# Two weight blocks of the last expert parked in idle buffers, softmax scaling moved into the turn of the probabilities, and two reorderings

### What does this kernel compute?

```python
def reference(x, p, ...):
    for i in range(DEPTH):                       # DEPTH = 2
        if i == N_A_LAYERS:                      # once, ahead of layer 1
            k_sh, v_sh = jnp.split(rmsnorm(x, kv_norm) @ w_kv, 2, axis=-1)
        h = rmsnorm(x, norm_mix[i])
        mix = hgrn2_mixer(...) @ a_w_o[i]  if i < N_A_LAYERS  else  chunk_attention(...) @ b_w_o[j]
        x = x + mix
        x = x + hier_moe(rmsnorm(x, norm_ffn[i]), ...)
        x = x + (p[i] @ ple_w_proj[i]) * jax.nn.sigmoid(rmsnorm(x, norm_ple[i]) @ ple_w_gate[i])
    return rmsnorm(x, final_norm)

# one expert: D_MODEL = 1024, D_EXPERT = 512, three weight blocks of 2 MB each
hid = silu(xb @ w_gate[e]) * (xb @ w_up[e]);  y = hid @ w_down[e]
# one head of attention: 16 heads of 64
w = jax.nn.softmax(where(valid, q @ k.T * ATTN_SCALE + bias, NEG_INF));  o = w @ v
```

### Which lines change?

The change has four parts.

- A new buffer `parked` of two blocks lies over hT_hi, hT_lo and w_hi. The gate and up blocks (21 and 22 of the last body) of expert 31 are loaded into it right behind slot 6 and ahead of slot 4; the loop's last body leaves these two out, and TensorE reads them from there.
- GpSimd makes, for each head and each half of the tokens, the identity scaled by the reciprocals (`diag`), and TensorE turns the probabilities by a product with it. ScalarE's `weigh` falls away.
- In the attention the last heads of the first half are turned inside the projection of the second half's values, parts of the output product stand between the heads of the second half, and VectorE's splits stand elsewhere.
- All four parts of the embedding's projection stand ahead of the ranks; ScalarE scales hn[:, 1] later and takes its first embedding result earlier.

```diff
+PARKED = (BODY_BLOCKS - 3, BODY_BLOCKS - 2)
+PARKED_SLOTS = tuple(k % RING for k in PARKED)
...
+        parked = nc.alloc_sbuf_tensor_at("parked", [P, 2, SLOT], F32, offset=parked_at)
+        diag = [hn_flat[:, D + 256 * h:D + 256 * h + 256].rearrange("p (t q) -> p t q", t=NT) for h in range(2)]
...
+            def load_parked(layer):
+                for n, w in enumerate((moe_w_gate, moe_w_up)):
+                    sp.dma_start(parked[:, n], w[layer][EXPERTS - 1].rearrange("(p c) n -> p (c n)",
+                                                                               c=NC)).then_inc(parked_in[layer], 16)
...
                         load_expert(layer, 0, slot)
+                        if slot == W_LO_SLOT:
+                            load_parked(layer)
...
                     for k in range(BODY_BLOCKS - RING):
+                        if k + RING in PARKED:
+                            continue
                         wait_read(layer, r * EXPERTS + (EXPERTS - BODY_E), k)
                         load_expert(layer, BODIES - 1, k + RING)
...
+            for n in range(B_HEADS):
+                pool.wait_ge(rec_ready, n + 1)
+                if n >= 2:
+                    pool.wait_ge(pT_ps, n - 1)
+                for t in range(NT):
+                    last = pool.tensor_scalar(diag[n % 2][:, t], ident[:], s_rec[:, n, t:t + 1], None, ALU.mult)
+                last.then_inc(diag_ready, 1)
...
-                act.wait_ge(rstd_ready, stage + 1)
-                act.activation(hn[:, 1], hn[:, 1], ACT.Copy, scale=rstd[:, 1:2]).then_inc(normed_1, 1)
+                act.activation(spare[:, 7 + layer:8 + layer], ones[:, 0:1], ACT.Exp)
+                projected(layer, 0, 0)
...
-                projected(layer, 0, 0)
+                projected(layer, 0, 1)
                 act.wait_ge(dif_ready[layer], 2)
                 act.activation(top_x, top_d, ACT.Exp).then_inc(rexp_done[layer], 1)
-                projected(layer, 0, 1)
+                act.activation(hn[:, 1], hn[:, 1], ACT.Copy, scale=rstd[:, 1:2]).then_inc(normed_1, 1)
...
-                exps(first)
-                exps(first + 1)
-                weigh(first)
-                for n in range(first + 1, end):
-                    weigh(n)
-                    if n + 1 < end:
-                        exps(n + 1)
+                for n in range(first, end):
+                    exps(n)
...
                     turned(n)
+                    if n == HALF_B:
+                        split_first_half()
                     if n == first + 4:
                         attended(2 * h)
+                    if n == end - 1:
+                        low(dve, ("b", 8 + h), range(5))
                 attended(2 * h + 1)
-                if h == 0:
-                    low(dve, ("b", 8))
...
-            low(dve, ("b", 9))
+                low(dve, ("b", 8 + h), range(5, PIECES))
...
                 embedding(0, 0)
                 embedding(0, 1)
+                embedding(1, 0)
+                embedding(1, 1)
 
                 pe.wait_ge(chosen_ready[layer], 1)
...
-                embedding(1, 0)
-                embedding(1, 1)
...
-                    here(s_gate, k_of[s_gate])
-                    here(s_up, k_of[s_up])
+                    both = ring[:, s_gate:s_gate + 2]
+                    if k_of[s_gate] in resident:
+                        both = parked
+                        pe.wait_ge(parked_in[layer], r * 32 + 32)
+                    else:
+                        here(s_gate, k_of[s_gate])
+                        here(s_up, k_of[s_up])
...
-                pe.wait_ge(weighed, n + 1)
+                pe.wait_ge(diag_ready, n + 1)
...
-                for m in range(3):
+                for m, t in enumerate((1, 1, 0)):
                     to = P * ((m + 1) % 3)
-                    last = pe.transpose(pb[:, 2, to:to + P], probs[n % 2][:, P * m:P * m + P], ident[:])
+                    last = pe.matmul(pb[:, 2, to:to + P], probs[n % 2][:, P * m:P * m + P], diag[n % 2][:, t],
+                                     start=True, stop=True)
...
+            def last_values(n):
+                if n == HALF_B - 2:
+                    pe.wait_ge(s_ready, 8)
+                    project_qkv(5, free_none, lambda c: last_pair(n, c, (1, 2, 4)))
+            def first_mixed(n):
+                u = {2: (0, 1), 4: (2, 3), 6: (4, 5)}.get(n, ())
+                if u:
+                    add_mixed("b", 8, 2, u)
+                if n == HALF_B - 2:
+                    turn_probs(HALF_B + n)
+                    p_v(HALF_B + n - 2)
+                    add_mixed("b", 8, 2, (6, 7))
+                    turn_probs(HALF_B + n + 1)
```

More of the change, by code:

```diff
@@ L131, in build @@
         qT_lo = nc.alloc_sbuf_tensor_at("qT_lo", [P, NC, SEQ], F32R, offset=xs_at)
+        parked_at = -(-nc.sbuf_base // 32) * 32
         hT_hi = sb("hT_hi", [P, NC, SEQ], F32R)
@@ L155, in build @@
         ms_0 = sb("ms_0", [P, NT])
-        spare = sb("spare", [P, 7])
+        spare = sb("spare", [P, 9])
         ms = sb("ms", [P, NT])
@@ L249, in build @@
         moe_freed = sems("moe_freed")
+        parked_in = sems("parked_in")
         out_done = sem("out_done")
@@ L292, in build @@
         injected = sem("injected")
-        rec_ready, weighed = sem("rec_ready"), sem("weighed")
+        rec_ready, diag_ready = sem("rec_ready"), sem("diag_ready")
         pre_ready, fin_0, fin_1 = sem("pre_ready"), sem("fin_0"), sem("fin_1")
@@ L468, in after_experts @@
                     if j < DENSE_RING:
-                        wait_read(layer, more * EXPERTS + (EXPERTS - BODY_E), BODY_BLOCKS - RING + place[phase, j][0])
+                        s = place[phase, j][0]
+                        wait_read(layer, more * EXPERTS + (EXPERTS - BODY_E),
+                                  max(k for k in range(BODY_BLOCKS) if k % RING == s and k not in PARKED))
                     else:
@@ L860, in _ @@
             softmaxes(1)
+            high(act, ("b", 9), range(5))
             act.wait_ge(oa_ps, 4)
             load_p(1)
-            high(act, ("b", 9), range(PIECES))
+            high(act, ("b", 9), range(5, PIECES))
             moe(1)
@@ L1209, in attended, with split_first_half @@
                     dve.tensor_tensor(lo, bank, hi.bitcast(F32), ALU.subtract).then_inc(ot_ready, 1)
+            def split_first_half():
+                dve.wait_ge(qkv_ps, 12)
+                dve.wait_ge(oa_ready, 2)
+                for c in (slice(0, 2), slice(2, 4)):
+                    step.link(dve.tensor_copy(hT_hi[:, c], oT[:, c]))
+                    dve.tensor_tensor(hT_lo[:, c], oT[:, c], hT_hi[:, c].bitcast(F32),
+                                      ALU.subtract).then_inc(ot_ready, 1)
             dve.wait_ge(late_in, 32)
@@ L1505, in moe, with experts @@
                 with pe.Fori(0, rounds) as r:
-                    with pe.Fori(0, BODIES) as i:
-                        it = r * BODIES + i
+                    with pe.Fori(0, BODIES - 1) as i:
                         for b in range(BATCHES):
-                            experts(layer, it, b)
-                return rounds
-            def experts(layer, it, b):
+                            experts(layer, r, i, b, ())
+                    for b in range(BATCHES):
+                        experts(layer, r, BODIES - 1, b, PARKED)
+                return rounds
+            def experts(layer, r, i, b, resident):
+                it = r * BODIES + i
+                in_body = 16 * BODY_BLOCKS // RING
                 def here(slot, k):
-                    pe.wait_ge(moe_landed[layer][slot], it * (16 * BODY_BLOCKS // RING) + 16 * (k // RING + 1))
+                    in_round = BODIES * in_body - (16 if slot in PARKED_SLOTS else 0)
+                    pe.wait_ge(moe_landed[layer][slot], r * in_round + i * in_body + 16 * (k // RING + 1))
                 pe.wait_ge(pick_ready[layer], it * BATCHES + (b + 1))
@@ L1546, in experts @@
                             last = pe.matmul(pb[SLOTS * g:SLOTS * g + SLOTS, 2, 0:256],
-                                             xg[:, c, at:at + SLOTS], ring[:, s_gate:s_gate + 2, cut:cut + P],
+                                             xg[:, c, at:at + SLOTS], both[:, :, cut:cut + P],
                                              start=c == 0, stop=c == NC - 1, tile_position=(0, SLOTS * g))
@@ L1589, in _, with project_qkv @@
             transposes_by_feature(3)
-            def project_qkv(n, free):
+            def project_qkv(n, free, behind=None):
                 kind, first = QKV[n][1], QKV_BANKS[n]
-                project = by_token if kind == 2 else by_feature
+                key, x_set, banks = ("b", 2 + n), 2 if kind == 0 else 3, (first, first + 1)
                 if n == 1:
                     pe.wait_ge(ht_ready, split_at(3, NC - 1))
-                for last in project(("b", 2 + n), 2 if kind == 0 else 3, (first, first + 1), free):
+                if kind == 2:
```

(25 more changed lines are left out.)

### Where does the old version spend its time?

How to read it: one execution, slowest core, us unless ns; L and a number is a source line. 1 busy time by engine, 2 the same in 40 slices (tenths; PEclk the granted TensorE clock), 3 DMA queues, 4 the chain that set the end, 5 groups by cost and what they waited for, 6 DMA issues and landing times.

```text
span 1339.4 us, 20844 instructions
## 1 busy us (share of the span) xinstructions
PE 918.8 (69%) x8853; PEld 614.8 (46%) x8853; DVE 352.0 (26%) x829; ACT 348.4 (26%) x756; POOL 13.8 (1%) x29
## 2 busy tenths in 40 slices
PE   7998985565656646555979868856665656575666
PEld 6887853242333424333669646533333323242335
DVE  5755431011011101011654464111110111010125
ACT  6654431010011011001755644201101110010026
POOL 1000000000000000000000000000000000000000
PEclk9989999797788888788989879988978889797889
DMA  9833669999999999999974133899999999999981
GB/s 353 303 120 126 249 253 422 422 419 420 419 420 422 418 424 418 420 423 402 323 246 152 70 126 134 326 421 421 416 419 424 421 420 420 420 422 420 422 344 47
DMA packets 82784, 457.73 MB, mean 342 GB/s; under 512 B 9320, under 2 KB 11904, under 8 KB 66304
## 3 DMA queue, kind: packets, MB, share of 16 engines
q1 hardware_dynamic: 79920, 453.37, 84.0%
q10 hardware_dynamic: 2768, 2.88, 0.8%
HBM read 455.19 MB, written 1.05 MB: 341 GB/s over the span
## 4 chain that ended last, share of the span: by engine, by line
PE 46%; DMA 39%; DVE 6%; ACT 3%; issue 3%; SPq 3%; DVEq 0%; ACTq 0%
DMA ring<-in_moe_w_up_dram 36%; PE pb L1546 11%; PE pb L1319 7%; PE pb L1301 7%; PE pb L1522 5%; PE acc L1573 4%; PE pb L1564 4%; PE acc L1338 3%; SPq L428 3%; DMA ring<-in_ple_w_gate_dram 2%; PE pb L1482 1%; PE pb L1611 1%; DVE w_lo L398 1%; DVE hT_lo L911 1%; PE pb L1551 1%
## 5 line engine op out<-in xcount | busy, mean ns | idle before, releaser
L1546 PE MATMUL pb<-ring,work 128*32 128x256 f32 x4096 | 299.9, 457 | 252.1 <-DMA ring<-in_moe_w_up_dram 251.8
L1546 PEld LDWEIGHTS pb<-ring,work 128*32 128x32 f32 x4096 | 164.8, 131 | 381.5 <-issue 335.6
L1129 DVE TENSOR_TENSOR work<-work,pb 128x128 f32<-128x128 f32 x64 | 18.4, 288 | 521.3 <-ACT work L759 521.3
L759 ACT ACTIVATE work<-pb 128x128 f32<-128x128 f32 x64 | 17.8, 278 | 496.8 <-PE pb L1546 496.8
L1564 PE MATMUL pb<-ring,work 128*32 128x256 f32 x2048 | 123.8, 382 | 25.0 <-ACT work L761 25.0
L398 DVE TENSOR_TENSOR w_lo<-ring,w_hi 128x512 fp32r<-128x512 f32 x176 | 114.7, 690 | 68.8 <-ACT w_hi L389 65.1
L389 ACT ACTIVATE w_hi<-ring 128x512 fp32r<-128x512 f32 x176 | 104.7, 631 | 90.2 <-PE pb L1301 40.1
L1134 DVE COPY work<-pb 32x256 f32<-32x256 f32 x128 | 54.3, 424 | 178.4 <-PE pb L1564 177.6
L1564 PEld LDWEIGHTS pb<-ring,work 128*32 128x32 f32 x2048 | 61.6, 109 | 68.6 <-ACT work L761 31.2
L766 ACT ACTIVATE work<-pb 32x256 f32<-32x256 f32 x128 | 47.8, 373 | 134.4 <-PE pb L1564 132.8
L1522 PE MATMUL pb<-work,hn 128*128 128x128 f32 x512 | 65.3, 290 | 16.1 <-issue 16.0
(11 more groups left out here) (227 smaller groups left out, 949.6 us busy)
## 6 DMA issues: line engine op xcount, KB each, us to landing
ring<-in_moe_w_down_dram SPq DMA_DIRECT2D x64, 2048.0 KB, 28.9
ring<-in_moe_w_gate_dram SPq DMA_DIRECT2D x64, 2048.0 KB, 30.8
ring<-in_moe_w_up_dram SPq DMA_DIRECT2D x64, 2048.0 KB, 30.8
ring<-in_a_w_in_dram SPq DMA_DIRECT2D x7, 2048.0 KB, 17.1
ring<-in_ple_w_gate_dram SPq DMA_DIRECT2D x4, 2048.0 KB, 27.9
ring<-in_w_kv_dram SPq DMA_DIRECT2D x4, 2048.0 KB, 27.1
ring<-in_a_w_o_dram SPq DMA_DIRECT2D x2, 2048.0 KB, 18.7
ring<-in_b_w_q_dram SPq DMA_DIRECT2D x2, 2048.0 KB, 20.6
```

The costliest lines, as they stand in the source:

```text
L1546: last = pe.matmul(pb[SLOTS * g:SLOTS * g + SLOTS, 2, 0:256], xg[:, c, at:at + SLOTS], ring[:, s_gate:s_gate + 2, cut:cut + P], start=c == ...
```

### What were the times without the change?

| what | before |
|---|---|
| time, median of 3 runs (lowest to highest) | 1340.89 us (1340.61 to 1341.29) |
| the profiled execution: its time, its span | 1341.24 us, 1339.4 us |
| TensorE matmul / VectorE / ScalarE / GpSimd busy | 918.8 / 352.0 / 348.4 / 13.8 us |
| mean granted clock of TensorE | 0.877 |
| DMA, share of the chain that ended last | 39% |
| DMA share and GB/s, 200 to 560 us (experts of layer 0) | 1.01, 420 |
| DMA share and GB/s, 900 to 1240 us (experts of layer 1) | 1.01, 421 |
| DMA share and GB/s, 160 to 165 us and 165 to 170 us | 0.92, 318 and 0.25, 103 |
| DMA share and GB/s, 175 to 180 us and 180 to 185 us | 0.53, 164 and 0.62, 261 |
| experts of layer 1, last wait for a weight block ends | 1289.01 us |

### Faster or slower?

The edit saved 0.53% of the run time.

| | before | after |
|---|---|---|
| median (lowest to highest), 5 runs each | 1340.61 us (1338.25 to 1341.29) | 1332.48 us (1330.73 to 1335.22) |
| ratio, 95% interval | | 0.9947 (0.9930 to 0.9963) |
| the profiled execution's span | 1339.4 us | 1331.2 us |
| TensorE matmul busy, instructions | 918.8 us, x8853 | 921.8 us, x8901 |
| ScalarE / GpSimd busy | 348.4 / 13.8 us | 336.8 / 33.8 us |

The kernel is 8.1 us faster, where 30 were forecast. The kernel can be cut at events that both traces have: VectorE's copy of the accumulator into hn behind each mixing product and each expert stage, and the first score product. The differences of the stages add up to that of the spans.

The account below looks back on a forecast made before the run. Both expert stages were taken as bound by the weight stream, the stretches between by handovers among TensorE, ScalarE and VectorE. Parking 20, embedding 0 and attention 10 gave 30 us: 1311 us, with 1303 to 1323 holding it 8 times in 10.

Parts of the forecast that it names:

- the embedding ahead of the ranks: Embedding projection moved before the ranks: layer 1's first expert about 2.5 us earlier, layer 0 3 us later, sum about 0.
- the new order: Attention, pair turned inside the values projection, splits elsewhere: 8 us back there, 2 from the output product between heads.
- the diagonals replace ScalarE's scaling at about the same latency: Attention: GpSimd's scaled identities take over from ScalarE's scaling at about equal latency; no time of its own in the sum.
- The danger named: Attention: GpSimd over 2 us a head slower, 32 over 16; parked blocks only delay slot 4: 1350 us; chance of slower 0.03.
- the parking: Both expert stages: last expert's two blocks loaded while the stream stands still, 10 us for each layer, 20 in all.

### Why was the prediction wrong?

Forecast were 1311 us, 30 less than before: 20 by parking two blocks of the last expert in idle buffers, 0 by the embedding ahead of the ranks, 10 in the attention. Measured were 1332.5, 8 less.

**The main cause: the attention lost 8.7 us instead of gaining 10.** Between its first score and the mixed result it takes 85.9 us, before 77.2. The greater part of this loss is the form of the turn. With scaled identities in place of the scaling, a transposition became a float32 product, which TensorE runs as six records a head in place of three (0.94 us against 0.55 at the full clock, 1.65 against 0.90 at the low one). With ScalarE scaling and the turn as a product the attention takes 85.8 us; with that one line a transposition again, 80.0, and the kernel 1324.0 us and not 1330.4. One line from transposition to product in the kernel before cost 4.5 us. The rest of the loss, 2.8 us, is the new order of the work.

**Two steps failed.** The larger by its distance from the forecast is the term of 10 us for the new order in the attention: the order costs 1.9 to 2.8 us. The other is the sentence that the diagonals replace ScalarE's scaling at about the same latency. That was true of GpSimd: with ScalarE scaling again the attention is 0.05 us shorter. But it looked at the engines that hand over and not at the one that takes over: the product on TensorE, which costs 5.8 us, stood nowhere in the sum. The danger named, that GpSimd would be over 2 us a head too slow and the parking bring nothing, was on the wrong engine, and its price of 1350 us does not follow from its own terms, which give 1363 (1341 and 32, less the 10 of the attention).

**The new order** was forecast at 8 us where the halves meet and 2 in the second half. Where the halves meet it gave 5.1 in the changed kernel (23.86 us to 18.81) and 5.7 with the turn a transposition again, the right mechanism, over-sized; and VectorE's split of the first half's results, 2.1 us of this, only moved into the last part. The last part took it all back: with the turn a transposition and the embedding where it was before it takes 45.2 us against 37.7, with the same 178 instructions on TensorE. The output product was put between the heads to fill TensorE's waits, but TensorE had been idle there for only 2.1 of 37.7 us, and now it is idle for 8.0: 2.05 us of it behind the moved split, 3.46 in front of the last 48 products. The product also stands ahead of turns that were ready. The chain of waits of the changed kernel shows both ends of it:

```profile
781.35 5.17 PE acc L1356 x12
786.51 0.67 PE pb L1654 x6
...
802.55 0.68 PE pb L1654 x6
803.23 0.02 issue
803.26 0.56 DVE xs L1207
803.81 3.00 DVE w_lo L404 x5
806.82 0.61 DVE hT_hi L1222
807.43 0.02 issue
807.45 0.70 DVE hT_lo L1223
808.15 0.04 issue
808.20 13.60 PE acc L1356 x48
```

While the product runs for 5.17 us in front of the turn at 786.51, VectorE and ScalarE run out of work; what they do next waits for that turn:

```profile
787.22 0.56 DVE L1207 COPY xs<-pb 128x384 f32<-128x384 f32 x1 [4.80 <-PE pb L1654]
787.28 0.51 ACT L855 ACTIVATE work<-xs,work 128x256 f32<-128x256 f32 x1 [6.62 <-PE pb L1654]
```

How much of the loss this delay makes, no run separates. At the end VectorE makes five splits (3.00 us) ahead of the evacuation that TensorE waits for, while the output product that used to stand here has been spent between the heads; with the five splits behind the evacuation the attention is 1.4 us shorter. After that wait of 3.46 us the granted clock is 0.66 in 805 to 815 us (of levels 0.5 and 1, which are 1.2 and 2.4 GHz), and 48 products take 13.60 us where they would take 11.0 at the rate of before (an estimate from 24 in 5.49 us). This fits "TensorE: Matmul & The Clock Gate", Part 1, of the Trainium skill: the clock is gated by how busy the array has been. Altogether the new order alone costs the attention 1.9 us with the embedding where it was (79.2 against 77.2), and 2.8 with the embedding moved (80.0).

**The embedding ahead of the ranks** was forecast at 3 us later in layer 0 and 2.5 earlier in layer 1. In layer 0 it costs 4.9: the stage takes 474.2 us with it and 469.3 without, in kernels that differ only in the embedding's place and ScalarE's order around it. The wait was right and the clock left out: the vector chain behind the ranks is laid open, and TensorE waits 3.56 us for it, so that the gather for the first experts starts 3.3 us later; then it runs at a lower clock, 5.47 us where it took 3.84. In layer 1 the gather starts 1.6 us earlier, where 2.5 were forecast, but there too it comes behind a wait, of 3.31 us, and takes 5.45 us where it took 3.73. So the first refill of the ring is issued 27.5 us behind the mixed result with the move and 27.4 without, and over the stage nothing comes back: 472.3 us and 472.2.

**The parking** was right, in mechanism and size. Alone it brought 20.7 us, with 20 forecast: the two blocks pass while the DMA engines would stand idle, and the two stages are 10.8 and 9.7 us shorter. It is the whole of the gain: all else in the change takes some 13 us of it back, by the medians 6.4 the form of the turn, 3.3 the embedding, 1.6 the new order, and 2.1 GpSimd. By the medians only the first is clear of the scatter; in the traces the embedding costs layer 0's stage 4.9 us, the new order costs the attention 1.9 to 2.8, and GpSimd 0.05.

### What carries over to other kernels?

When scaling is folded into a transposition by a scaled identity, price it on TensorE: here the float32 product was twice the records of the transposition, and the trace of the kernel before already had float32 products whose records could be set against their calls (64 records for the 32 calls of an expert's first product). Before work is put between dependent steps "to fill the waits", read that engine's busy share in that stretch; here it was over nine tenths, and the work delayed the steps behind it and was missed later, where it had covered a handover. Work that moves out of one stretch lands in another, so add up both. Loading ahead into dead buffers paid about what its bytes take in the stream (20.7 us for four blocks), because they passed in a gap of it; a delay of the first consumer, whose reads restart the stream, cost the stage the same time (4.9 us for a refill issued 4.9 us later).

### What did the runs show that was not expected?

- The same three turns a head cost more or less with the stretch they stand in: as products in the kernel before, 2.0 us for six heads at the start of the attention, where the granted clock was 0.71, and 0.8 us for the eight of the last part, where it was 0.95 (0.88 with transpositions).
- A TensorE that waited for some 3.5 us ahead of a block of products came back at a low clock three times in the changed kernel: 5.47 us for 32 gathers behind a wait of 3.56 us, 5.47 again behind 3.30 us (3.84 and 3.73 before), and 13.60 us for 48 products behind 3.46 us.
- Taking a cause of a wait away moved it to the next one in line: with the evacuation ahead of the splits TensorE waited 2.21 us for the first split, not 0.
